# Late norms of a decoder layer: squares folded on GpSimd, shorter sums placed between the gate and up products

## The edit

ScalarE writes the upper four tiles of the squares before the lower four, and GpSimd adds the upper half onto the lower one and then the second quarter onto the first; two matmuls with the ones are left per third. The sum of each third stands between its gate and its up product (in the projection: behind its u product). The first gate weights are split into high and low parts before the first up weights, each with a semaphore of its own, and ScalarE and VectorE take their parts of the norm in another order.

```diff
@@ -250,6 +250,7 @@
         self.sq_done = mem.sem(name + "_sq_done")
+        self.folded, self.folded_twice = mem.sem(name + "_folded"), mem.sem(name + "_folded_twice")
         self.sum_done = mem.sem(name + "_sum_done")
...
@@ -261,11 +262,21 @@
     def square(self, act, xT, c):
-        for k in range(0, KT, KT // 2):
-            if c:
-                act.wait_ge(self.sum_done, 2 * c - 1 + (k > 0))
-            act.activation(self.sq[:, k:k + KT // 2], xT[:, k:k + KT // 2, chunk(c)],
-                           ACT.Square).then_inc(self.sq_done, 1)
+        half = KT // 2
+        if c:
+            act.wait_ge(self.folded, c)
+        act.activation(self.sq[:, half:KT], xT[:, half:KT, chunk(c)], ACT.Square).then_inc(self.sq_done, 1)
+        if c:
+            act.wait_ge(self.sum_done, c)
+        act.activation(self.sq[:, 0:half], xT[:, 0:half, chunk(c)], ACT.Square).then_inc(self.sq_done, 1)
+
+    def fold(self, pool, c):
+        half, quarter = KT // 2, KT // 4
+        pool.wait_ge(self.sq_done, 2 * c + 2)
+        pool.tensor_tensor(self.sq[:, 0:half], self.sq[:, 0:half], self.sq[:, half:KT], ALU.add).then_inc(self.folded, 1)
+        pool.wait_ge(self.folded, c + 1)
+        pool.tensor_tensor(self.sq[:, 0:quarter], self.sq[:, 0:quarter], self.sq[:, quarter:half],
+                           ALU.add).then_inc(self.folded_twice, 1)
 
...
@@ -280,12 +291,9 @@
             pe.wait_ge(self.var_done, c)
-        for k in range(KT):
-            if k % (KT // 2) == 0:
-                pe.wait_ge(self.sq_done, 2 * c + (k > 0) + 1)
-            mm = pe.matmul(bank[:, 0:CH], self.K["ones"][:], self.sq[:, k, :], start=(k == 0), stop=(k == KT - 1))
-            if k % (KT // 2) == KT // 2 - 1:
-                mm.then_inc(self.sum_done, 1)
+        pe.wait_ge(self.folded_twice, c + 1)
+        pe.matmul(bank[:, 0:CH], self.K["ones"][:], self.sq[:, 0, :], start=True, stop=False)
+        pe.matmul(bank[:, 0:CH], self.K["ones"][:], self.sq[:, 1, :], start=False, stop=True).then_inc(self.sum_done, 1)
 
...
@@ -295,7 +303,7 @@
     def mean_square(self, dve, bank, c):
-        dve.wait_ge(self.sum_done, 2 * c + 2)
+        dve.wait_ge(self.sum_done, c + 1)
         self.step.wait(dve)
...
@@ -358,6 +366,7 @@
         down_done, down_free = mem.sem(name + "_down_done"), mem.sem(name + "_down_free")
+        first_hi, first_split = mem.sem(name + "_first_hi"), mem.sem(name + "_first_split")
         ONE = 1
...
@@ -365,6 +374,8 @@
             def _(pool):
+                for c in range(CHUNKS):
+                    norm.fold(pool, c)
                 if copies:
...
@@ -394,9 +405,11 @@
                     act.wait_ge(gu_landed[s], 32 * i + 32)
-                    if not first:
-
-                        act.wait_ge(up_done, UNITS * i + ONE if s else UNITS * i - CHUNKS + ONE)
+                    if first:
+                        act.activation(gu_hi[s][:, 0], gu_raw[s][:, 0], ACT.Copy).then_inc(first_hi, 1)
+                        act.activation(gu_hi[s][:, 1], gu_raw[s][:, 1], ACT.Copy).then_inc(gu_hi_done[s], 1)
+                        return
+                    act.wait_ge(up_done, UNITS * i + ONE if s else UNITS * i - CHUNKS + ONE)
                     act.activation(gu_hi[s][:], gu_raw[s][:], ACT.Copy).then_inc(gu_hi_done[s], 1)
...
@@ -407,12 +420,10 @@
                     high_gu(1, i)
-                    if first:
-                        norm.root(act, 1)
                     for c in range(CHUNKS):
                         silu(i, 0, c)
-                        if first and c == 0:
-                            norm.root(act, 2)
+                        if first and c + 1 < CHUNKS:
+                            norm.root(act, c + 1)
                     act.wait_ge(wd_landed, 16 * i + 16)
...
@@ -421,14 +432,14 @@
 
+                norm.high(act, xT, h_hi, 0)
                 norm.square(act, xT, 0)
-                norm.high(act, xT, h_hi, 0)
+                high_gu(0, 0, True)
+                norm.high(act, xT, h_hi, 1)
                 norm.square(act, xT, 1)
-                high_gu(0, 0, True)
                 norm.root(act, 0)
-                norm.high(act, xT, h_hi, 1)
+                norm.high(act, xT, h_hi, 2)
                 norm.square(act, xT, 2)
-                norm.high(act, xT, h_hi, 2)
                 pair(0, False, True)
...
@@ -447,11 +458,15 @@
                 norm.low(dve, xT, h_hi, h_lo, 0)
+                dve.wait_ge(first_hi, 1)
+                dve.tensor_tensor(gu_lo[0][:, 0], gu_raw[0][:, 0], gu_hi[0][:, 0].bitcast(F32),
+                                  ALU.subtract).then_inc(first_split, 1)
+                dve.wait_ge(gu_hi_done[0], 1)
+                dve.tensor_tensor(gu_lo[0][:, 1], gu_raw[0][:, 1], gu_hi[0][:, 1].bitcast(F32),
+                                  ALU.subtract).then_inc(gu_split[0], 1)
+                norm.low(dve, xT, h_hi, h_lo, 1)
                 norm.mean_square(dve, sum_bank, 0)
-                low_gu(0, 0)
-                norm.low(dve, xT, h_hi, h_lo, 1)
                 norm.invert(dve, 0)
-                norm.mean_square(dve, sum_bank, 1)
                 norm.low(dve, xT, h_hi, h_lo, 2)
...
@@ -481,10 +496,9 @@
                             low_gu(1, i)
-                            norm.invert(dve, 1)
-                            norm.mean_square(dve, sum_bank, 2)
-                        if first and c == 1:
-                            norm.invert(dve, 2)
+                        if first and c + 1 < CHUNKS:
+                            norm.mean_square(dve, sum_bank, c + 1)
+                            norm.invert(dve, c + 1)
                     dve.wait_ge(wd_hi_done, i + 1)
...
@@ -510,14 +524,19 @@
                 pe.sem_inc(down_done, ONE)
-                norm.total(pe, sum_bank, 0)
-                norm.total(pe, sum_bank, 1)
 
...
                     for j, (bank, done) in enumerate(((gate_bank[b], gate_done), (up_bank[b], up_done))):
+                        if first and c == 0:
+                            if j == 0:
+                                pe.wait_ge(first_split, 1)
+                            else:
+                                pe.wait_ge(gu_split[0], 1 + ONE)
+                        if first and j:
+                            norm.total(pe, sum_bank, c)
                         for k in range(KT):
...
@@ -527,11 +546,10 @@
                     for s in range(2):
-                        pe.wait_ge(gu_split[s], i + 1 + ONE)
+                        if s or not first:
+                            pe.wait_ge(gu_split[s], i + 1 + ONE)
                         for c in range(CHUNKS):
                             gate_up(i, s, c, first and s == 0)
-                            if first and s == 0 and c == 0:
-                                norm.total(pe, sum_bank, 2)
                     pe.wait_ge(wd_split, i + 1 + ONE)
...
@@ -1324,14 +1344,14 @@
 
+                norm.high(act, trunk, h_hi, 0)
                 norm.square(act, trunk, 0)
-                norm.high(act, trunk, h_hi, 0)
+                high(0)
+                norm.high(act, trunk, h_hi, 1)
                 norm.square(act, trunk, 1)
-                high(0)
                 norm.root(act, 0)
-                norm.high(act, trunk, h_hi, 1)
+                norm.high(act, trunk, h_hi, 2)
                 norm.square(act, trunk, 2)
-                norm.high(act, trunk, h_hi, 2)
                 norm.root(act, 1)
...
@@ -1440,16 +1460,16 @@
                 norm.low(dve, trunk, h_hi, h_lo, 0)
-                norm.mean_square(dve, sum_bank, 0)
                 low(0)
                 norm.low(dve, trunk, h_hi, h_lo, 1)
+                norm.mean_square(dve, sum_bank, 0)
                 norm.invert(dve, 0)
-                norm.mean_square(dve, sum_bank, 1)
                 norm.low(dve, trunk, h_hi, h_lo, 2)
                 take_u(0, 0, 0)
+                norm.mean_square(dve, sum_bank, 1)
                 norm.invert(dve, 1)
+                take_u(0, 0, 1)
                 norm.mean_square(dve, sum_bank, 2)
-                take_u(0, 0, 1)
                 norm.invert(dve, 2)
...
@@ -1534,12 +1554,11 @@
 
-                norm.total(pe, sum_bank, 0)
-                norm.total(pe, sum_bank, 1)
-                u_unit(0, 0, 0, True)
-                norm.total(pe, sum_bank, 2)
-                for m, c in ((0, 1), (0, 2), (1, 0), (1, 1), (1, 2)):
-                    u_unit(0, m, c)
+                for c in range(CHUNKS):
+                    u_unit(0, 0, c, c == 0)
+                    norm.total(pe, sum_bank, c)
+                for c in range(CHUNKS):
+                    u_unit(0, 1, c)
                 pe.wait_ge(inv_ready, 1)
```

## The program it belongs to

```python
def rmsnorm(x, g):            # x * rsqrt(mean(x*x) + 1e-6) * g
    ...
def layer(x):
    x = x + 0.5 * swiglu_ffn(x, n_ffn1, w1_gate, w1_up, w1_down)   # norm, silu(h@gate) * (h@up) @ down
    h = rmsnorm(x, n_mix)
    z = h @ w_in              # q, k/v of three branches, gates, pooling input u
    x = x + concat(attention(z), pool_mixer(u)) @ w_out
    x = x + 0.5 * swiglu_ffn(x, n_ffn2, w2_gate, w2_up, w2_down)
    return x
y = rmsnorm(layer(x), n_final)
```

## The kernel as it stood

| | before |
|---|---|
| time, median of 3 | 2969.27 us |
| profiled execution: time, span | 2973.97 us, 2972.1 us |
| TensorE matmul busy | 2705.3 us, 91% |
| VectorE busy | 1482.1 us, 50% |
| ScalarE busy | 889.2 us, 30% |
| GpSimd busy | 378.2 us, 13% |
| mean granted TensorE clock | 0.966 |

### One profiled run, no edit

The page is one execution under the profiler, slowest core; times in us unless marked ns, Lnnn a source line. Parts: engine busy times, 40 slices in busy tenths (PEclk is TensorE's granted clock), DMA queues, the critical chain, the costliest instruction groups (busy, mean ns, idle before and its releaser), DMA issues. The chain is left out here.

```text
span 2972.1 us, 45681 instructions
## 1 busy us (share of the span) xinstructions
PE 2705.3 (91%) x17724; PEld 2536.2 (85%) x17724; DVE 1482.1 (50%) x2839; ACT 889.2 (30%) x1554; POOL 378.2 (13%) x425
## 2 busy tenths in 40 slices
PE   4899988999999999999778888676999999999997
PEld 4898987999999999888766666446899999999996
DVE  4444446444444444453157667453274444454445
ACT  4656555111111111223356556332221111111102
POOL 4444430000000000000012222550000000000000
PEclk9999999999999999999879889898999999999998
DMA  4131315111111110022211010783211111112101
GB/s 174 61 121 65 118 63 162 43 43 42 42 42 42 43 56 14 25 108 69 82 38 44 22 44 33 256 263 123 62 53 49 51 42 42 42 46 64 32 0 59
DMA packets 163285, 206.47 MB, mean 69 GB/s; under 512 B 11310, under 2 KB 144303, under 8 KB 160266
## 3 DMA queue, kind: packets, MB, share of 16 engines
q1 hardware_dynamic: 151858, 142.29, 15.4%
q0 software_dynamic: 11296, 62.45, 5.8%
HBM read 190.87 MB, written 18.01 MB: 70 GB/s over the span
## 5 line engine op out<-in xcount | busy, mean ns | idle before, releaser
L406 ACT ACTIVATE f_act_gate<-f_act_gate 128x352 f32<-128x352 f32 x132 | 65.8, 498 | 1185.8 <-DVE f_act_gate L463 1185.7
L500 DVE SCALAR_TENSOR_TENSOR trunk<-f_down,trunk 128x352 f32<-128x352 f32 x528 | 275.8, 524 | 207.9 <-PE f_down L104 207.9
L102 PE MATMUL f_up<-f_h_hi,f_gu_hi 128*128 128x352 f32 x1056 | 344.5, 326 | 0.0
L102 PE MATMUL f_gate<-f_h_hi,f_gu_hi 128*128 128x352 f32 x1056 | 344.3, 326 | 0.0
L104 PE MATMUL f_up<-f_h_hi,f_gu_lo 128*128 128x352 f32 x1056 | 342.7, 325 | 0.0
L104 PE MATMUL f_gate<-f_h_hi,f_gu_lo 128*128 128x352 f32 x1056 | 342.5, 324 | 0.0
L102 PE MATMUL f_down<-f_a_hi,f_wd_hi 128*128 128x352 f32 x1056 | 340.6, 323 | 0.0
L103 PE MATMUL f_gate<-f_h_lo,f_gu_hi 128*128 128x352 f32 x1056 | 340.5, 322 | 0.0
L103 PE MATMUL f_up<-f_h_lo,f_gu_hi 128*128 128x352 f32 x1056 | 340.1, 322 | 0.0
L103 PE MATMUL f_down<-f_a_lo,f_wd_hi 128*128 128x352 f32 x1056 | 338.4, 320 | 0.0
L104 PE MATMUL f_down<-f_a_hi,f_wd_lo 128*128 128x352 f32 x1056 | 338.0, 320 | 0.0
(11 more groups left out here) (359 smaller groups left out, 5451.5 us busy)
## 6 DMA issues: line engine op xcount, KB each, us to landing
f_gu_raw<-in_w_ffn_gate_dram SPq DMA_DIRECT2D x44, 512.0 KB, 4.1
f_gu_raw<-in_w_ffn_up_dram SPq DMA_DIRECT2D x44, 512.0 KB, 5.4
f_wd_raw<-in_w_ffn_down_dram SPq DMA_DIRECT2D x22, 1024.0 KB, 5.0
as_pages<-in_cache_kv_slc_dram SPq DMA_DIRECT2D x128, 128.0 KB, 3.3
as_pages<-in_cache_kv_slc_dram POOLq DMA_DIRECT2D x128, 128.0 KB, 3.4
at_spread<-saved_rows SPq DMA_DIRECT2D x16, 768.0 KB, 3.9
x_saved<-trunk SPq DMA_DIRECT2D x2, 2112.0 KB, 13.8
trunk<-x_saved SPq DMA_DIRECT2D x1, 4224.0 KB, 12.8
```

The costliest lines, as they stand in the source:

```text
L102: pe.matmul(out, w_hi, x_hi, start=first, stop=False)
L406: act.activation(act_gate[:, b, :], act_gate[:, b, :], ACT.Silu).then_inc(silu_done, 1)
L500: dve.scalar_tensor_tensor(xT[:, m, chunk(c)], down_bank[n % 4][:, 0:CH], 0.5, xT[:, m, chunk(c)], ALU.mult, ALU.add).then_inc(down_free, 1)
```

## On the chip

New time over old: 1.0069, so slower.

| | before | after |
|---|---|---|
| time, median | 2969.69 us (2966.52 to 2972.22) | 2990.31 us (2989.56 to 2993.18) |
| ratio to before | | 1.0069 (1.0055 to 1.0083) |
| profiled execution: span | 2972.1 us | 2988.9 us |
| GpSimd busy | 378.2 us | 426.1 us |
| VectorE busy | 1482.1 us | 1509.3 us |

The account below looks back on a forecast made before the run. TensorE was taken to bound the feed-forward stages once gate and up products run, with the late norm ahead. 6 us from the projection and 0.5 us from two feed-forward stages gave 2963 us, range 2956.5 to 2969.

Parts of the forecast that it names:

- the charge for the folds: Each third's GpSimd additions: estimated 3.6 us for 1,408 columns and 1.8 us for 704, 5.4 us per third.
- the strongest way to a slower kernel: GpSimd and VectorE slow each other while both work, 3 to 4 us per stage, about 2974 us; slower had chance 0.07.
- The first gate product: Feed-forward stage start: by instruction order, this product moves from 473.0 to about 467.3, ahead of any sum.
- a wait of 2.3 us before the third gate product: Feed-forward stage: TensorE waits 2.3 us there, because banks come free only behind VectorE's inversion.
- The two later waits of the prediction: Feed-forward stage: waits of 2.2 and 1.1 us before the two units after the third gate product.
- a tie was foreseen: Feed-forward stages: each ends within 1 us of before; the two together give 0.5 us of the forecast gain.
- a gain of 6 us was claimed: Projection stage: the six u products end some 6 us earlier, with TensorE busy behind them.
- the wait before the third u product: Projection stage: 4 us of TensorE waiting for the low parts, beside another wait of 3 us for the fold.
- the length of an inversion: Norm's chain on VectorE: each inversion costs about 4.6 us, 2.34 of it the reciprocal.
- the waits for banks without contention: Feed-forward stage: waits of 2.3, 2.2 and 1.1 us before the third gate product and the next two units.
- the waits for VectorE's chain take back what starting the products earlier wins: Feed-forward stages: without new waits six gate and up units end some 5.5 us earlier; the rest is given back.
- The cold start of the first gate product: Feed-forward stage start: the first product runs on an idle TensorE, charged about 2.7 us (sixteen cold passes 7.66 against 5.00).

## Afterwards

### Why the prediction was wrong

The forecast was 2963 us, a gain of 6 us; the change took 2990.3 us, a loss of 20.6 us.

**Main cause.** GpSimd's additions stop VectorE. With the additions alone left out, so that three quarters of the squares are missing from the sums, the changed kernel took 2969.9 us: 20.4 us less, which is the loss but for 0.2 us. VectorE, with the same 2841 instructions, was busy 25.2 us less. Most of the 20.4 us isn't a wait for the sums: with the additions made but no sum waiting for them, the kernel took 2985.0 us, still 15.1 us more than without. With the same additions on VectorE it took 2978.9 us.

The single instructions show it too. In the changed kernel the eight low parts of the last third took 8.42 us and without additions 4.07; the split of the first gate half 3.34 us and 1.23; the low parts of the projection's first weights 7.04 us and 2.77. A single instruction that normally takes 0.58 us lasted 3.53 us, about one addition of 3.2 to 3.6 us. An instruction with one tile as input isn't stretched: the reciprocal took 2.35 us beside two additions and 2.35 us without. The blocking works in both directions: the addition of 704 columns beside a VectorE split took 2.55 us against a median of 1.83. The Trainium skill, page "SBUF — State Buffer", section "Who interferes with whom", says that a VectorE instruction with two inputs in SBUF and a GpSimd instruction that reads SBUF exclude each other for a whole instruction; by that rule each addition costs VectorE up to its full length, and the trace agrees, with 4.35 us lost on the low parts under 5.46 us of additions.

**The step that failed** is the charge for the folds, GpSimd's additions of the squares. The prediction took 5.4 us per third on GpSimd as latency beside a VectorE at its usual prices. The latency was right (3.23 and 1.83 us by the medians, 5.1 together), and TensorE waited for an addition only once, 2.7 us in the projection. What was left out of the sum is the time that VectorE loses meanwhile. It had been named as the strongest way to a slower kernel, but outside the sum, with a chance of 0.07 for a slower kernel, at 3 to 4 us per stage and with 2974 us as its time; measured it was 5.8, 7.5 and 4.8 us in the three stages of the profiled executions, and 20.4 us by the medians.

**It grew on its way.** The first gate product had been forecast about 9.0 us behind the stage's first load. Without additions it came 10.6 us behind it, and with them, held back by the late split, 12.5 us. Then the late low parts turned a wait of 2.3 us before the third gate product (predicted: 2.3) into 6.15 us. Behind that TensorE restarted at 1.2 GHz: the granted clock was 0.55 in the 6 us that followed, where without additions it stayed at 1.00. The two later waits of the prediction, 2.2 and 1.1 us (1.7 and 0.5 without additions), didn't follow in that stage.

**The gain that was forecast beside it did not come either.** Without any additions the changed kernel only equals the one before (ratio 0.9997). The old order of work with the short sums and no additions took 2960.7 us: the short sums by themselves are worth about 9.8 us, and the new order costs 9.2 of them. In the feed-forward stages a tie was foreseen, and without additions they came out 0.5 and 2.0 us longer; in the projection it was not. There a gain of 6 us was claimed, and without additions the stage took 155.95 us against 156.38. Two things were missing. The new order begins with an instruction that needs the norm's gain, which ScalarE waited for, and no row of the prediction had this load. In the projection stage without additions ScalarE began 2.1 us behind the stage's first load, in the kernel before 0.4 us ahead of it; in feed-forward 1 of the changed kernel it began 1.6 us behind that load, and in the kernel before together with it. And the wait before the third u product, predicted at 4 us, was 6.8 us without additions and 8.2 in the changed kernel. TensorE then restarted at half clock: the granted clock was 0.73 in the 8 us from 1278 us on, and 1.00 with unused products ahead. Keeping TensorE busy there and at the stage's start gave 3.2 us of the stage, by one profiled execution of each kernel. No run divides the rest of the 9.2 us.

**What held:** the length of an inversion (4.4 us from its reciprocal to its last product, put at about 4.6), the waits for banks without contention (4.4 us in three waits against 5.6 predicted), and that in the feed-forward stages the waits for VectorE's chain take back what starting the products earlier wins. The cold start of the first gate product was charged with 2.7 us; by the kernels without additions it cost 1.4 us (its 24 products took 5.55 us, and 4.16 us behind unused products that had kept TensorE busy).

### What to carry to other kernels

Work moved to an idle GpSimd is not free for VectorE. Count up to its length once more as a loss of VectorE wherever VectorE reads two SBUF tiles, and ask whether that stretch sets when banks come free. Here 48 us of additions on GpSimd made VectorE's instructions 25.2 us longer. When VectorE made the same additions itself, 2.5 us per third instead of 5.1, its busy time rose by 21.4 us, and the kernel was 11.4 us faster than with GpSimd.

No kernel with whole sums beat the one before. The matmuls saved were worth 9.8 us. The additions cost 20.4 us on GpSimd in the new order and 24.2 in the old one, where TensorE also stood idle for them, and 9.0 us on VectorE in the new order, which itself costs 9.2. The additions on VectorE in the old order were not run; 2960.7 and 9.0 us give an estimate of 2970 us, a tie with the kernel before.

Before the first product of a stage is moved ahead, look at what has kept TensorE running there. In the kernel before, the sum products came first: the first sixteen took 7.66 us, the next sixteen 5.00, and the first gate product behind them ran at the full clock (granted clock 1.00 from 471 to 478 us); in the changed kernel the first gate product began at the half clock (0.70 in the same stretch).

### What the runs showed of the hardware

- Addition of two float32 tiles: GpSimd 3.16 to 3.63 us for 1,408 columns, VectorE 1.62 us for the same. The Trainium skill, page "GPSIMD Engine Reference", section "3.1 Elementwise — side-by-side cycle accounting", has the ratio at 1.96 for 2,048 columns; here it is 3.23 / 1.62 = 2.0.
- VectorE busy time includes being blocked: it was 1509.3 us with the additions on GpSimd and 1484.1 us without them, with 2841 instructions each time. A busy time that grows without new work is a sign of contention to look into, and min/median/max of a line shows the single instruction that was held (572/580/3532 ns).
- In feed-forward 1, TensorE came back at full clock from a wait of 2.3 us (granted clock 1.00 in the 6 us behind it, without additions) and at half clock from one of 6.15 us (0.55 in the 6 us behind it, with them).
